# Building a sparse gate matrix by adding DMAs into memory, in a hybrid encoder block

### Which function is being tuned?

```python
# T = 512 tokens, D = 2048, 8 heads, top 16 per head, experts numbered i * 128 + j
top_s, top_i = lax.top_k(s, 16)                       # per head and half of the query
cand_s = top_s[:, :, 0, :, None] + top_s[:, :, 1, None, :]
best_s, best_pos = lax.top_k(cand_s.reshape(T, 8, 256), 16)
expert_idx = take_along_axis(cand_i, best_pos)        # [T, 8, 16]
gate = softmax(best_s)                                # [T, 8, 16]
a = einsum('tkd,td->tk', expert_u[expert_idx], x)
hid = gelu(a) * gate
out = einsum('tk,tkd->td', hid, expert_v[expert_idx])
```

### What does the change do?

The gate matrix lies in memory as [j, i, token]. It is zeroed early, by 16 stores of zeros that SyncE issues among the halves of `w_in`. VectorE turns the selected expert numbers into addresses, and GpSimd issues 384 indirect DMAs, each of 128 single numbers (one per partition) that are added at their addresses. During them (chunks 32 to 103 of `expert_u`) VectorE makes the low parts of the weights, and GpSimd takes them back at chunk 104. The one-hot products, their sums and their stores are gone, and so are three groups of transposes. The last stage loads the gate matrix in rows of 384 tokens, where it was blocks of 32.

```diff
-U_1, U_2, U_3, U_B, U_C = 24, 8, 8, 48, 40
-TB = 32
+U_1, U_2, U_C = 24, 92, 12
+TG = TD // P
+LOW_FROM, LOW_TO = 32, 104
+SCATTERS = [(tt, TOPK * h + k) for h in range(PH) for tt in range(TG) for k in range(TOPK)]
...
-        gmat_dram = dram("gate_matrix_scratch", [NTB, P, NK, TB])
+        gates_dram = dram("gate_matrix_scratch", [NK, P, TD])
...  SyncE, in the stream of w_in
+                    if w is w_in and n in range(24, 40):
+                        sp.wait_ge(zeros_made, 1)
+                        sp.dma_start(gates_dram[HT * (n - 24):HT * (n - 23)].rearrange("j p t -> p j t"), zeros)\
+                            .then_inc(gates_zeroed, 16)
...  GpSimd
-            low_halves(2 * C_PQ + 4, 2 * C_V + 4)
+            low_halves(2 * C_PQ + 4, 2 * (C_U + LOW_FROM))
+            gate_values = gates_dram.rearrange("j i (t o) -> (j i t) o", o=1)
+            def add_gate(tt, e):
+                if tt == 0 and e == 0:
+                    pool.wait_ge(sparse_index, N_INDEX)
+                    pool.wait_ge(gates_zeroed, 16 * NK // HT)
+                if e % TOPK == 0 and e:
+                    pool.wait_ge(gates_added[tt], 16 * e)
+                nc.gpsimd.indirect_dma_start(gate_values, bass.IndirectOffsetOnAxis(gate_index[:, tt, e:e + 1], 0),
+                                             sel[:, 2, tt, e:e + 1], None, compute_op=ALU.add)\
+                    .then_inc(gates_added[tt], 16)
+            for tt, e in SCATTERS:
+                add_gate(tt, e)
+            pool.wait_ge(w_lo_made, 2 * (C_U + LOW_TO))
+            low_halves(2 * (C_U + LOW_TO), 2 * C_V + 4)
...  ScalarE
-            act.wait_ge(sel_saved, 2)
-            ... (48 chunks with the stores of the staged gates)
+            for t in range(TG):
+                act.wait_ge(gates_added[t], 16 * P)          # after chunk 115, before the gates are loaded
...  VectorE, early
+            V.memset(early_b[:], 0.0).then_inc(zeros_made, 1)
...  VectorE, after the softmax of the gates
-            with dve.Fori(0, NTB // 2) as i:
-                ... (one-hots, and the sums of the products)
+            index_step(6, V.scalar_tensor_tensor(gate_place, sel[:, 1, 0:TG], float(P), sel[:, 0, 0:TG],
+                                                 ALU.mult, ALU.add))
+            for t in range(TG):
+                index_step(7 + t, V.tensor_scalar(gate_place[:, t], gate_place[:, t], float(TD), small[:, 68 + t:69 + t],
+                                                  ALU.mult, ALU.add))
+            index_step(10, V.tensor_copy(gate_index, gate_place))
+            dve.wait_ge(w_lo_made, 2 * (C_U + LOW_FROM))
+            with dve.Fori(0, (LOW_TO - LOW_FROM) // 2) as i:
+                for s in range(4):
+                    dve.wait_ge(w_hi_made, 4 * i + (2 * (C_U + LOW_FROM) + s + 1))
+                    V.tensor_tensor(wlo[s][:], raw[s][:], whi[s][:], ALU.subtract).then_inc(w_lo_made, 1)
...  TensorE
-            pe.wait_ge(gate_soft, 3)
-            for k in range(3):
-                for tt in range(TT - 1):
-                    ins = M.transpose(bank[4 + k][:, P * tt:P * tt + P], sel[:, k, tt], ident)
-            expert_chunks(U_1 + U_2, U_3)
-            ... (48 chunks, 96 halves, each followed by:)
-                        for k in range(4):
-                            ins = M.matmul(bank[2 + k // 2][:, 2 * P * (k % 2):2 * P * (k % 2) + 2 * P], oh_i[:, slot],
-                                           oh_j[:, slot].rearrange("p h j -> p (h j)"), start=True, stop=True)
-            expert_chunks(first + U_B, U_C)
+            expert_chunks(2, NK - 2)
```

More of the change, by code:

```diff
@@ L69 @@
 HALVES = 2 * (C_V + NK)
-U_1, U_2, U_3, U_B, U_C = 24, 8, 8, 48, 40
-TB = 32
+U_1, U_2, U_C = 24, 92, 12
 TD = T - P
-NTB = TD // TB
+TG = TD // P
 NE = NK * NK
@@ L78 @@
 ROW_LAG = 3
-assert U_1 + U_2 + U_3 + U_B + U_C == NK and U_B == 8 * (NTB // 2)
+LOW_FROM, LOW_TO = 32, 104
+N_INDEX = 16
+assert U_1 + U_2 + U_C == NK
 assert N_MEM_GATES + DIL_S * N_DIL_GATES + HG * N_HG_GATES == N_GATE
@@ L265, in encoder_block_kernel @@
         early_b = sb("early_mix_or_one_hots", [P, 6, T])
-        ghi, glo = early_a[:, 0].bitcast(F32R), early_a[:, 1].bitcast(F32R)
-        oh_i = early_b[:, 0:2].rearrange("p a b -> p (a b)").rearrange("p (a b) -> p a b", b=P).bitcast(F32R)
-        oh_j = early_b[:, 2:6].rearrange("p a b -> p (a b)").rearrange("p (a h b) -> p a h b", h=2, b=P).bitcast(F32R)
         def early(k):
@@ L327, in encoder_block_kernel @@
         gate_soft = sem("gate_soft")
[L328 to L334, removed]
+        zeros_made = sem("zeros_made")
+        gates_zeroed = sem("gate_matrix_zeroed")
+        gates_added = [sem(f"gates_added{t}") for t in range(TG)]
         gelu_out = [sem(f"gelu_out{b}") for b in range(2)]
         residual_in = sem("residual_in")
-        gmat_in = [sem(f"gmat_in{b}") for b in range(2)]
+        gates_read = [sem(f"gate_matrix_in{b}") for b in range(2)]
         gelu_in = [sem(f"gelu_in{b}") for b in range(4)]
@@ L504, in encoder_block_kernel @@
         eg = qpt
-        gstage = carve(2 * T, 2, NK, TB)
-        assert 2 * T + 2 * NK * TB <= 2 * T + TT * 2 * PH * NK
         a = Area()
@@ L511, in encoder_block_kernel @@
         htmp = a(2, TD)
-        gsb = early_b[:].rearrange("p a b -> p (a b)").rearrange("p (r b x) -> p r b x", r=2, b=NTB)
+        gsb = early_b[:].rearrange("p a b -> p (a b)").rearrange("p (r j t) -> p r j t", r=2, j=4)
         agb = tab[:, 0:4 * TD].rearrange("p (a b) -> p a b", a=4)
@@ L517, in encoder_block_kernel @@
         gate_sparse, act_sparse, hid_sparse = per_token[2:5]
+        gate_index = tab[:, 4 * TD + 5 * P:4 * TD + (5 + TG) * P].bitcast(U32).rearrange("p (a b) -> p a b", a=TG)
+        gate_place = sw.rearrange("p a b c -> p (a b c)")[:, 0:TG * P].rearrange("p (a b) -> p a b", a=TG)
         mxs = small[:, 0:8]
@@ L549, in stream @@
                         sp.dma_start(raw[s][:], w[4 * i + s]).then_inc(w_loaded[s], 16)
+            zeros = early_b[:].rearrange("p a b -> p (a b)").rearrange("p (j t) -> p j t", j=HT)
             row_pieces = v_rows.rearrange("(jb jl i) (kt d) -> jb kt i jl d", jl=HT, i=P, d=P)
@@ L595, in _ @@
             odd_tiles(2, y, xhi, xlo)
-            low_halves(2 * C_PQ + 4, 2 * C_V + 4)
+            assert 2 * LOW_FROM % 4 == 0 and 2 * LOW_TO % 4 == 0
+            low_halves(2 * C_PQ + 4, 2 * (C_U + LOW_FROM))
[13 more added lines that the diff above has]
+            low_halves(2 * (C_U + LOW_TO), 2 * C_V + 4)
             act_values = act_dram.rearrange("j i (t o) -> (j i t) o", o=1)
@@ L601, in gather_act @@
                 if e == 0:
-                    pool.wait_ge(sparse_index, 8)
+                    pool.wait_ge(sparse_index, N_INDEX)
                     for b in range(2):
@@ L657, in _ @@
             act.sem_inc(acc2_free, 2)
-            for s_ in (*gate_out, dil_out, hg_out, *gelu_out, *gmat_out):
+            for s_ in (*gate_out, dil_out, hg_out, *gelu_out):
                 act.sem_inc(s_, 16)
@@ L803, in _ @@
             act.wait_ge(pads_zero, 4)
+            act.wait_ge(gates_zeroed, 16 * NK // HT)
             act.dma_start(early_a[:], mix_dram[0:2].rearrange("k p t -> p k t")).then_inc(mix_in[0], 16)
@@ L1014, in _ @@
             expert_chunks(U_1, U_2)
-            expert_chunks(U_1 + U_2, U_3)
-            act.wait_ge(sel_saved, 2)
[L1018 to L1030, removed]
+            for t in range(TG):
+                act.wait_ge(gates_added[t], 16 * P)
             def load_gates(s, r):
-                act.dma_start(gsb[:, r], gmat_dram[:, :, bass.ds(8 * s + 4 * r, 4), :]
-                              .rearrange("b p j t -> p b (j t)")).then_inc(gmat_in[r], 16)
+                act.dma_start(gsb[:, r], gates_dram[bass.ds(8 * s + 4 * r, 4)].rearrange("j p t -> p j t"))\
+                    .then_inc(gates_read[r], 16)
             def load_gelu(s, k):
@@ L1048, in _ @@
             for b in range(2):
-                act.wait_ge(gelu_out[b], 8 * (first + U_B) + 16)
+                act.wait_ge(gelu_out[b], 8 * (U_1 + U_2) + 16)
             act.dma_start(y, res_dram.rearrange("k p t -> p k t")).then_inc(residual_in, 16)
-            expert_chunks(first + U_B, U_C - 2, early_a)
+            expert_chunks(U_1 + U_2, U_C - 2, early_a)
             def hidden_first(k):
@@ L1118, in _ @@
                 dve.sem_inc(s_, 1)
-            dve.sem_inc(gmat_saved, 2)
             dve.sem_inc(up.sem, 2 * len(UP))
@@ L1617, in _ @@
             V.tensor_tensor(e, e, brcp.unsqueeze(2).broadcast_to([P, TT * PH, TOPK]), ALU.mult).then_inc(gate_soft, 1)
[L1619 to L1623, removed]
             def index_step(n, ins):
@@ L1630, in _ @@
             index_step(1, V.tensor_tensor(hid_sparse, ident, iota, ALU.mult))
-            index_step(2, V.reduce_sum(small[:, 78:79], hid_sparse, AX_X))
-            index_step(3, V.tensor_scalar(small[:, 78:79], small[:, 78:79], float(TD), None, ALU.add))
```

(42 more changed lines are left out.)

### What does the profiler show before the change?

How to read it: one execution, slowest core, us unless ns; L and a number is a source line. 1 busy time by engine, 2 the same in 40 slices (tenths; PEclk the granted TensorE clock), 3 DMA queues, 4 the chain that set the end, 5 groups by cost and what they waited for, 6 DMA issues and landing times.

```text
span 4467.2 us, 59846 instructions
## 1 busy us (share of the span) xinstructions
PE 4375.5 (98%) x21541; PEld 3816.9 (85%) x21541; DVE 2084.8 (47%) x3454; ACT 1373.8 (31%) x1814; POOL 2277.0 (51%) x1100
## 2 busy tenths in 40 slices
PE   6999999999999999999999999999999999999998
PEld 5878788888887787888888888888889999999998
DVE  6422444345555524992004666610003477777665
ACT  5222333333335423222322222222223322323332
POOL 5333244434443444444444444444447888888774
PEclk9999999999999999999999999999999999999999
DMA  6555466666668773233333444453335799999983
GB/s 231 179 176 169 145 209 190 186 193 189 184 186 263 231 220 101 91 107 123 119 121 134 164 148 157 155 195 122 120 122 180 235 334 333 332 341 339 350 310 109
DMA packets 523342, 870.17 MB, mean 195 GB/s; under 512 B 30272, under 2 KB 358336, under 8 KB 504640
## 3 DMA queue, kind: packets, MB, share of 16 engines
q1 hardware_dynamic: 384896, 566.30, 40.3%
q10 hardware_dynamic: 115776, 167.69, 10.7%
q0 software_dynamic: 22528, 134.30, 7.9%
HBM read 784.55 MB, written 217.84 MB: 224 GB/s over the span
## 4 chain that ended last, share of the span: by engine, by line
PE 79%; issue 10%; POOL 7%; DVE 2%; DMA 2%; ACT 1%; ACTq 0%; POOLq 0%; DVEq 0%
PE banks L1753 25%; PE banks L1754 25%; PE banks L1755 25%; POOL w_lo L583 3%; POOL w_lo L623 2%; DMA arena<-expert_rows_scratch,constants 2%; PE banks L2095 1%; PE banks L1948 1%; POOL constants L605 1%; POOL arena L615 0%; DVE arena L1182 0%; DVE x_lo L1683 0%; ACT w_hi L637 0%; PE banks L2043 0%; DVE arena L1677 0%
## 5 line engine op out<-in xcount | busy, mean ns | idle before, releaser
L1753 PE MATMUL banks<-x_hi,w_hi 128*128 128x512 f32 (+1 forms) x6464 | 2425.2, 375 | 25.4 <-DVE x_lo L1683 8.4
L1754 PE MATMUL banks<-x_lo,w_hi 128*128 128x512 f32 (+2 forms) x6592 | 2446.1, 371 | 0.0
L1755 PE MATMUL banks<-x_hi,w_lo 128*128 128x512 f32 (+1 forms) x6464 | 2407.6, 372 | 0.0
L583 POOL TENSOR_TENSOR w_lo<-w_raw,w_hi 128x1024 fp32r<-128x1024 f32 x572 | 1392.5, 2436 | 1943.8 <-ACT w_hi L637 1943.7
L1753 PEld LDWEIGHTS banks<-x_hi,w_hi 128*128 128x128 f32 x6464 | 1217.0, 188 | 203.9 <-issue 13.2
L1754 PEld LDWEIGHTS banks<-x_lo,w_hi 128*128 128x128 f32 x6592 | 1244.0, 189 | 166.1 <-issue 1.4
L1755 PEld LDWEIGHTS banks<-x_hi,w_lo 128*128 128x128 f32 x6464 | 1216.3, 188 | 175.1
L637 ACT ACTIVATE w_hi<-w_raw 128x1024 fp32r<-128x1024 f32 x824 | 866.5, 1057 | 1440.5 <-PE banks L1755 1332.9
L623 POOL TENSOR_TENSOR w_lo<-w_raw,w_hi 128x1024 fp32r<-128x1024 f32 x252 | 608.0, 2422 | 141.7 <-ACT w_hi L637 136.1
L1708 DVE SCALAR_TENSOR_TENSOR banks<-arena,constants,banks 128x2048 f32<-128x2048 f32 x127 | 298.8, 2353 | 145.3 <-DMA arena<-expert_rows_scratch,constants 143.4
L1683 DVE TENSOR_TENSOR x_lo<-arena,x_hi 128x384 fp32r<-128x384 f32 x128 | 125.6, 981 | 409.1 <-ACT x_hi L1042 408.8
(11 more groups left out here) (245 smaller groups left out, 2407.5 us busy)
## 6 DMA issues: line engine op xcount, KB each, us to landing
expert_rows_scratch<-w_v SPq DMA_DIRECT2D x256, 512.0 KB, 4.8
w_raw<-w_u SPq DMA_DIRECT2D x256, 512.0 KB
w_raw<-w_v SPq DMA_DIRECT2D x256, 512.0 KB
w_raw<-w_in SPq DMA_DIRECT2D x200, 512.0 KB
gate_matrix_scratch<-arena ACTq DMA_DIRECT2D x12, 2048.0 KB, 7.3
early_mix_or_one_hots<-gate_matrix_scratch ACTq DMA_DIRECT2D x32, 768.0 KB
constants<-gelu_scratch ACTq DMA_DIRECT2D x128, 192.0 KB
gelu_scratch<-arena ACTq DMA_DIRECT2D x86, 256.0 KB, 2.0
```

The costliest lines, as they stand in the source:

```text
L583: nc.gpsimd.tensor_tensor(wlo[s][:], raw[s][:], whi[s][:], ALU.subtract).then_inc(w_lo_made, 1)
L1753: M.matmul(out, whi[s][:, k], h, start=f, stop=False)
L1754: M.matmul(out, whi[s][:, k], l, start=False, stop=False)
L1755: ins = M.matmul(out, wlo[s][:, k], h, start=False, stop=e)
```

### How fast was the old version?

| | before |
|---|---|
| median time | 4467.54 us |
| profiled execution, own time | 4468.97 us |
| its span | 4467.2 us |
| TensorE matmul busy | 4375.5 us (98%), 21541 matmuls |
| VectorE busy | 2084.8 us (47%) |
| ScalarE busy | 1373.8 us (31%) |
| GpSimd busy | 2277.0 us (51%) |
| DMA, mean rate | 195 GB/s, 870.17 MB |

### What was predicted before the run?

TensorE was taken to bound the kernel in the product with expert_u. The sum -47 (one-hot products) - 1.5 (transposes) + 8 (zeros), about -41 us, gave 4427 us, 8 times in 10 within 4414 to 4462 us.

### Faster or slower?

New time over old: 0.9878, so faster.

The changed kernel takes 4413.84 us (median of 4, 4413.45 to 4415.29) against 4468.22 us (median of 4) for the kernel before: a ratio of 0.9878, 95% interval 0.9864 to 0.9892, so 54.4 us faster. The forecast was 4427 us within 4414 to 4462 us. The direction was right; the gain was larger than the 41 us forecast and lies just past the low end of the range.

A forecast was written before the change was run, and what follows sets the result against it.

The forecast's parts named there:

- the one-hot products: On TensorE in the product with expert_u: removing them saves 0.49 us from each of 96 halves, 47 us.
- nine transposes: On TensorE: their removal is worth about 1.5 us more, by an estimate.
- zeroing the gate matrix: SyncE's queue, around 180 to 320 us: sixteen stores of 1.57 MB ahead of weights, charged 8 us, 0 to 20 possible.
- What VectorE did beside them: VectorE's one-hots and sums in the expert_u product were hidden and count for nothing.
- a deficit of 33 us: SyncE's queue: about 8.2 us of transfers per 6.1 us half, so some 33 us behind over 16 halves.
- the ring of four buffers: Buffers for the weights: they absorb some 25 us of the queue's deficit from the zeros.
- the price of a store: Each store of zeros, 1.57 MB in SyncE's queue, takes some 4.5 to 5 us, by an estimate.
- The adding DMA: On GpSimd, chunks of expert_u: 0.96 us each, 384 need about 400 us with gaps, 785 us available; holds up to 2.0 us.
- the forecast's strongest way to the other side: Adding DMAs of about 2.4 us need 920 us; TensorE waits some 135 us at chunk 104, kernel about 4560 us.
- VectorE's part: Making low parts of expert_u weights: a 128x1024 subtraction needs at most 2.38 us, under 5.45 us a half.

### Why was the forecast right in direction and too small in size?

The forecast was a gain of 41 us: 47 us for the one-hot products, 1.5 us for nine transposes, less 8 us for zeroing the gate matrix. The gain was 54.4 us. Of the 13 us between them 6.5 us are the price of the zeros, which was too high, and 6.0 us a shorter last stage, which the sum had at nothing without a reason; the products and transposes came out 0.9 us larger than said.

**The main cause, right.** The forecast said that TensorE bounds the stretch, and that four one-hot products after each of 96 halves of the weights cost it 0.49 us a half, 47 us, with 1.5 us more for nine transposes, an estimate that no run shows alone. From the first to the last gelu of the product with expert_u the kernel took 1432.1 us before and 1382.7 us after: 49.4 us of the 54.4 us gained. It is shown and not only argued that the columns did it: with four products of the same size put back after each half, without waits and with nobody reading them, the changed kernel took 4461.9 us instead of 4413.8 us, and the same stretch 1430.7 us. That is 48.0 us for 384 products, 0.125 us each. What VectorE did beside them had been hidden: it and the transposes together are worth 1.4 us.

**The zeros, mis-sized.** The forecast charged 8 us for sixteen stores of zeros that SyncE issues among the weights, from a deficit of 33 us less some 25 us that the ring of four buffers for the weights absorbs. Measured: at most 1.5 us. The low parts of the weights, in order of time, ran 1.03 us ahead of the kernel before at 304 us and 0.47 us behind at 357 us, and TensorE had no wait for `w_lo` there. In five more profiles with the same stores the shift was 0.06 to 1.54 us. The step that failed was the price of a store. The forecast added 4.5 to 5 us, an estimate without a row, to the 3.5 us of transfers that a half had, 8.2 us in all. The stores started from 214.9 to 316.7 us, 15 intervals of 6.8 us, while a half took TensorE about 5.7 us there (16 low parts from 213.2 to 304.1 us): the queue fell behind by 1.1 us a half, 17 us in all and not 33, less than the 25 us that the ring was said to hide. A store so added some 3.4 us to the 3.4 us (0.60 of 5.7 us) of a half. The windows of that stretch, after and (second fence) before, with busy us of PE, PEld, DVE, ACT and POOL, the granted clock, DMA share and GB/s:

```profile
214.00:317.00 103.00, 101.93 (x455) 82.67 (x453) 19.34 (x50) 27.26 (x43) 41.54 (x19) 1.00 1.05 374
```

```profile
213.00:315.00 102.00, 102.00 (x458) 83.47 (x456) 19.44 (x45) 25.60 (x41) 43.11 (x18) 1.00 0.60 180
```

The engines moved 374 GB/s with their time full, where 60% of it had moved 180 GB/s, which is 300 GB/s at a full share: either the zeros move at a better rate than the transfers they joined, or those take less of a full queue than their busy share said. Only the two together were measured.

**The last stage, not foreseen.** The forecast had no term for the gate matrix being read by rows of 384 tokens and not by blocks of 32. From the last gelu to the end the kernel took 1101.3 us before and 1095.3 us after. Without these 6 us and with the zeros at 1.5 us the sum would have been 47 us. What TensorE loses there is seen: over eight profiles the stage grows with its waits for the low part of the hidden values. With rows of tokens these were 2.9, 2.9, 3.7, 5.3 and 6.7 us and the stage 1095.3, 1095.2, 1095.2, 1096.6 and 1098.7 us; with the old blocks of 32 they were 8.4, 11.1 and 12.3 us and the stage 1101.3, 1106.8 and 1108.4 us (the first and the last are the kernel before, the other has the whole old layout under the new DMAs).

That the last stage belongs to the gain is also seen in the time: with the four products put back after each half, the changed kernel stayed 4.9 us under the kernel before (4461.9 against 4466.77 us, a ratio of 0.998 to 0.9999), and the stretch of the products accounts for 1.4 us of it. Why the waits differ stays open. The size of the pieces was ruled out: with pieces of 512 bytes out of whole rows the stage took 1095.2 us. The landing of the gate loads does not explain it either, 14.6 us with the old layout and 14.9 us with those pieces, nor does the product of gelu and gate by itself, 553 ns in the median with either layout. The layout goes with the longer stage in all eight profiles, but three are few, and the rival that the engines happen to fall against each other in another way is not excluded: with one layout the stage moved by 3.5 us, with the other by 7.1 us. The time of the kernel with the old layout, 4421.28 us at a ratio of 0.9891 (0.9874 to 0.9907), can't be told from 0.9878.

How a wait comes about, and what it costs, is to be seen around 3770 us in the kernel before. VectorE in order of time:

```profile
3752.89 3.44 DVE L1683 TENSOR_TENSOR x_lo<-arena,x_hi 128x384 fp32r<-128x384 f32 x1
...
3763.59 2.75 DVE L1677 TENSOR_TENSOR arena<-constants,early_mix_or_one_hots 128x384 f32<-128x384 f32 x1
...
3767.66 0.55 DVE L1683 TENSOR_TENSOR x_lo<-arena,x_hi 128x384 fp32r<-128x384 f32 x1
...
3771.94 1.65 DVE L1683 TENSOR_TENSOR x_lo<-arena,x_hi 128x384 fp32r<-128x384 f32 x1
```

and GpSimd in the same time:

```profile
3753.51 2.40 POOL L623 TENSOR_TENSOR w_lo<-w_raw,w_hi 128x1024 fp32r<-128x1024 f32 x1
...
3763.51 2.41 POOL L623 TENSOR_TENSOR w_lo<-w_raw,w_hi 128x1024 fp32r<-128x1024 f32 x1
...
3768.45 4.72 POOL L623 TENSOR_TENSOR w_lo<-w_raw,w_hi 128x1024 fp32r<-128x1024 f32 x2
```

The same VectorE instructions take 0.55 us when alone, and 1.65 to 3.44 us when GpSimd's subtraction runs: they end 0.4 us after it ends. TensorE waits for the last of them:

```profile
3770.76 0.34 PE L1755 MATMUL banks<-x_hi,w_lo 128*128 128x384 f32 x1
3773.73 0.68 PE L1753 MATMUL banks<-x_hi,w_hi 128*128 128x384 f32 x1 [2.63 <-DVE x_lo L1683]
3774.21 0.52 PE L1754 MATMUL banks<-x_lo,w_hi 128*128 128x384 f32 x1
3774.53 0.52 PE L1755 MATMUL banks<-x_hi,w_lo 128*128 128x384 f32 x1
```

In the wait its clock falls. Windows of the kernel before, columns as above:

```profile
3765.00:3770.00 5.00, 5.00 (x31) 5.00 (x30) 4.00 (x6) 3.45 (x5) 4.51 (x4) 1.00 0.96 349
3770.00:3775.00 5.00, 2.37 (x11) 2.06 (x10) 3.59 (x3) 1.55 (x2) 4.54 (x4) 0.86 0.99 333
3775.00:3780.00 5.00, 5.00 (x25) 5.00 (x24) 3.50 (x4) 0.19 (x1) 4.51 (x4) 0.80 1.07 390
```

The granted clock is 0.86 and 0.80 of full speed on average in the two windows of 5 us, so part of each was at 1.2 GHz and not 2.4. From 3770.76 to 3777.06 us TensorE started 11 matmuls, worth 1.9 us at the 0.173 us from start to start of this stretch: 4.4 us are lost for a wait of 2.6 us, the rest with starts 0.32 us apart and more. The Trainium skill, SBUF — State Buffer, section "Who interferes with whom", says that a VectorE instruction with two inputs in SBUF contends with a GpSimd instruction that reads SBUF, and calls the shared ports an exclusive lock. The rows above agree: VectorE's instructions are held to the end of GpSimd's, also the one of 3.44 us, which began 0.6 us before the subtraction.

**The adding DMA, wrong by a factor of two and yet without effect.** The forecast took a gather's 0.96 us of GpSimd for an adding DMA and counted 400 us for 384, so hardly any gap between them. They took 758 us, 1.97 us each: 1.55 us of issue, 0.30 us of gap, and the rest where VectorE made a low part (1.23 us) in the same time, as one of 2.57 us at 2399.1 us did beside a subtraction that began at 2399.0 us. With plain writes instead of adding, one took 0.96 us again, so the adding costs it 0.59 us; but with the gaps of 0.30 us even these took 1.36 us from start to start, 522 us in all. The forecast gave GpSimd 785 us, so up to 2.0 us each before TensorE waits, and the runs fit that: at 1.97 us GpSimd was done 28 us before it was needed. With the handover eight chunks earlier the same kernel took 4460.8 us, with one wait of TensorE of 42.3 us, and nearly the whole gain was gone. That the series still fitted was luck, for it took nearly twice the time forecast. In that run the handover came 87 us earlier, the series was done 6 us earlier, and TensorE waited 42 us; so by an estimate the changed kernel has some 40 us to spare, 28 us and what the ring hides. Adding DMAs of 2.2 us (758, 40 and the 54 us gained, over 384) would have cost the whole gain, by the same estimate: the forecast's strongest way to the other side, with 2.4 us, had been near.

**VectorE's part, right.** A low part took it 1.23 us, under the 2.38 us allowed, and TensorE waited for none.

### What carries over to other kernels?

Work that rides on a saturated TensorE costs its columns, however well its inputs are hidden: count them by the distance between starts, and move them to where there is idle time. Take the price of an indirect DMA for the very form used, and from start to start, since one that adds cost 1.55 us of issue where one that writes cost 0.96 us, with 0.30 us of gap behind either, and put the point at which its engine is needed again behind the end of the whole series, with the margin stated. Here the busy shares of two kinds of DMA traffic, added up, overstated the cost of the one that was added: look at how far the queue would fall behind per step, and what the ring hides.

### What did the runs show of the hardware that was not expected?

- An indirect DMA of 128 single numbers kept GpSimd 0.96 us in the median as a scattered write and 1.55 us with adding; as a gather, in the last stage of the kernel before, it was 0.95 us at the shortest and 1.10 us in the median. With adding, the packets of GpSimd's queue rose from 22528 to 77824, 144 for each of the 384; with plain writes they were 34816, 32 for each.
- GpSimd's indirect DMAs take longer beside VectorE's subtractions of two SBUF operands: 2.57 us and not 1.54 us for an adding one. The Trainium skill, SBUF — State Buffer, section "Who interferes with whom", reports that such an instruction did not stall DMAs in its measurement. For this form of DMA the rows differ: the issue is delayed.
- The table loads of ScalarE rose from 5 to 47 at its gelu and from 14 to 56 at its rounding of the weights, 84 more of 1.28 us each, 108 us of its time. The loops around them had been cut in another way; whether that is the cause was not tried. ScalarE had room: TensorE's waits for it were 2.4 us before and after.
